# Attention scores in a hybrid decoder layer: both products with 128 rows, a second key operand, two PSUM places for the first two heads

## Chip, cores and metric

One NeuronCore of a Trainium2 chip runs the whole program. The metric is the time of one execution on the device in microseconds, the median of the runs of a kernel; three runs of the kernel before gave 3353.30, 3358.09 and 3365.49 us.

## What is computed

The program is two layers of a decoder trunk on 1024 tokens of width 1024. The change lies in the first layer's attention: 8 heads of width 64, where a query sees its own block of 256 keys and three earlier blocks at most, chosen by a gate. With 1024 tokens there are four blocks, so the three choices take in every earlier block, and the result equals causal softmax attention over all earlier keys. That is how the kernel computes it.

```
proj = h @ w_in;  q, k, v, u = split(proj)
q = rmsnorm(q, q_norm);  k = rmsnorm(k, k_norm)          # per head of 64
# block n of 256 queries: own block causal, plus top-3 of the earlier blocks
o = sum over those blocks of softmax over (own + chosen) of (q k^T / 8) @ v
m = concat([o, conformer_conv(u)]) @ w_out;  x = x + g1 * m
```

The rest (a convolution module beside the attention, a Mamba-2 mixer, two mixtures of experts, the modulation of the second layer) is untouched by the change, except that GpSimd computes a part of that modulation while the attention runs.

## The kernel before, in words

The program is written engine by engine, in blocks that end with a barrier of all engines; each engine runs its instructions in the order written, and semaphores tie them. The block of the attention (line 1245 on) holds the streams of the five engines. In it a query or a key is split into a rounded part that TensorE takes at its fast rate for 4-byte numbers ("high") and a rest ("low"), and a product of two numbers is taken as high times high plus the two mixed terms.

**Operands of a head.** `QA` (128 x 1024) has the low part of the queries in rows 0 to 63 and the high part in rows 64 to 127; `KA` has the keys the other way round, high over low. One product of `QA` and `KA` so gives both mixed terms. The high-by-high term needs the high queries in rows 0 to 63: `copy_q` (line 1281) has GpSimd copy them into `QB`. The sets of operands go round four heads (`sets`).

**Two sorts of scores.** `scores(h, qt)` (line 1322) computes, for a tile of 128 queries, the scores of all keys up to the tile, only to find each query's largest: `maxes` (line 1506) on VectorE reduces them from PSUM banks 2 and 3. Each piece of up to 512 keys takes the product of `QA` and `KA` with 128 rows (line 1330) and that of `QB` and `KA` with 64 rows (line 1332); a tile's last piece adds the causal mask (line 1334). The maxima of a head's eight tiles are transposed (`turn_max`), split into high and low, and written into rows 64 to 127 of `QB` (`high_max` on ScalarE, `low_max` on VectorE). `scores_T(h, kt)` (line 1347) then computes the scores again, transposed, for a tile of 128 keys into banks 0 and 1, with three products to a piece: `KA` and `QA` (line 1358), the 64 upper rows of `KA` and `QB` (line 1360), and `selr` and `QB` (line 1361), which adds the negated maximum. `probs` on ScalarE takes the exponential out of PSUM, and `values` (line 1366) multiplies with the values in full 4-byte precision.

**The order.** Heads 0 and 1 have their `scores` ahead of the loop over heads. There and later, a tile waits until VectorE has reduced the tile before it, since there is one place in PSUM:

```
pe.wait_ge(m_done, h * NT + S_ORDER.index(qt))
```

The loop over heads then has eight steps. In step j TensorE issues `scores_T(h, j)`, the `scores` of head h + 2 that `NEXT[j]` names, `values(h, j - 1)`, and at some steps transposes: the sums and their inverses of head h - 1 at step 1, the maxima of head h + 1 at step 2, the queries and keys of head h + 3 at steps 4 and 5 (`turn_q`, `turn_k`). Heads 6 and 7 have no scores to issue beside them. ScalarE follows with `probs`, and copies the transposed queries and keys into `QA` and `KA` (`evac_q`, `evac_k`). VectorE has `maxes`, `low_qk` (the low parts, two operations from SBUF, here at step 7 for head h + 4), `low_max`, `reciprocals` and `normed`. GpSimd norms queries and keys (`norm_qk`) and, from head to head, one block of the second layer's modulation (`ada_block`, 15 operations); waits on `qb_out` keep it from running ahead of the copies. SP loads the weights of those blocks, later the output projection's weights and x again.

Of the kernel before, what the change touches and what calls it, by code (L numbers as in the profile page):

```python
# [12 lines left out]
P = 128  # L13
SEQ = 1024
# [95 lines left out]
def build(nc, ins, out, stages):  # L110
# [25 lines left out]
    with ctx:  # L136
# [785 lines left out]
        def hybrid_phase(layer):  # L922
# [250 lines left out]
            selr, at = place("select_r", at, (P,), f32r)  # L1173
# [10 lines left out]
            sel_ready, r_ready = sem("select_rows_ready"), sem("ident_mask_rounded")  # L1184
# [3 lines left out]
            q_out, k_out, qb_out = sem("q_evacuated"), sem("k_evacuated"), sem("q_high_copied")  # L1188
# [56 lines left out]
            with nc.Block() as block:  # L1245
# [21 lines left out]
                @block.gpsimd  # L1267
                def _(pool):
                    def norm_qk(h):

                        if h > 2:
                            pool.wait_ge(qb_out, max(h - 1, 3))
                        for n in range(2):
                            r = rqk[:, n * NT * HEADS:(n + 1) * NT * HEADS].rearrange("p (t h) -> p t h", h=HEADS)
                            v = qkv[:, n, :, h * HD:(h + 1) * HD]
                            last = nc.gpsimd.tensor_tensor(v, v, bc(r[:, :, h], 2, HD), ALU.mult)
                        last.then_inc(k_scaled, 1)
                        pool.wait_ge(k_scaled, h + 1)
                        nc.gpsimd.tensor_tensor(v, v, bc(gain, 1, NT), ALU.mult).then_inc(qk_ready, 1)

                    def copy_q(h):
                        QA, QB, KA = sets[h % 4]
                        pool.wait_ge(q_out, h + 1)
                        pool.wait_ge(qk_ready, min(h + 2, HEADS) if h > 2 else 3)
# [5 lines left out]
                    for h in range(3):  # L1290
                        copy_q(h)
# [12 lines left out]
                def _(pe):  # L1304
# [17 lines left out]
                    def scores(h, qt):  # L1322
                        QA, QB, KA = sets[h % 4]
                        pe.wait_ge(k_out, h + 1)
                        pe.wait_ge(qb_out, h + 1)
                        pe.wait_ge(m_done, h * NT + S_ORDER.index(qt))
                        for b in range(0, (qt + 1) * P, HALF):
                            n = min(HALF, (qt + 1) * P - b)
                            o = ps[:, 2 + b // HALF, 0:n]
                            nc.tensor.matmul(o, QA[:, qt * P:(qt + 1) * P], KA[:, b:b + n], start=True, stop=False)  # L1330
                            diag = b + n == (qt + 1) * P
                            last = nc.tensor.matmul(o, QB[top, qt * P:(qt + 1) * P], KA[top, b:b + n], start=False, stop=True)
                            if diag:
                                last = nc.tensor.matmul(ps[:, 2 + b // HALF, n - P:n], identr, maskr, start=False, stop=True, skip_group_check=True)
# [12 lines left out]
                    def scores_T(h, kt):  # L1347
                        QA, QB, KA = sets[h % 4]
                        if kt == 0:
                            pe.wait_ge(m_lo, h + 1)  # L1350
                        pe.wait_ge(p_done, h * NT + kt)
                        keys = slice(kt * P, (kt + 1) * P)
                        for b in range(2):
# [6 lines left out]
                            nc.tensor.matmul(o, KA[top, keys], QB[top, q0:q1], start=False, stop=False)  # L1360
                            last = nc.tensor.matmul(o, selr, QB[:, q0:q1], start=False, stop=True)
# [31 lines left out]
                    pe.wait_ge(sel_ready, 1)  # L1393
# [36 lines left out]
                def _(act):  # L1430
# [7 lines left out]
                    def evac_q(h):  # L1438
                        QA, QB, KA = sets[h % 4]
# [5 lines left out]
                    def evac_k(h):  # L1445
                        QA, QB, KA = sets[h % 4]
# [3 lines left out]
                    def high_max(h):  # L1450
                        QA, QB, KA = sets[h % 4]
# [40 lines left out]
                def _(dve):  # L1492
# [8 lines left out]
                    def low_max(h):  # L1501
                        QA, QB, KA = sets[h % 4]
                        dve.wait_ge(m_hi, h + 1)
                        v.tensor_tensor(QB[last32], both(6, last32), QB[last32].bitcast(f32), ALU.subtract).then_inc(m_lo, 1)

                    def maxes(h, qt):
                        dve.wait_ge(s_done, h * NT + S_ORDER.index(qt) + 1)
                        v.tensor_reduce(nmax[:, h, qt:qt + 1], both(2)[:, 0:(qt + 1) * P], X, ALU.max, negate=True).then_inc(m_done, 1)
# [11 lines left out]
                    v.tensor_scalar(selr, ones, selcol, None, ALU.mult).then_inc(sel_ready, 1)  # L1520
                    low_qk(0)
                    low_qk(1)
                    for h in range(2):
                        for qt in S_ORDER:
                            maxes(h, qt)
                        if h == 0:
                            low_qk(2)
                    low_max(0)
                    low_qk(3)
                    for h in range(HEADS):  # L1530
                        for j in range(NT):
                            if j == 1 and h:
                                reciprocals(h - 1)
                            if j == 2 and h:
                                normed(h - 1)
                            if j == 4 and h + 1 < HEADS:
# [4 lines left out]
                            if j == 7 and h + 4 < HEADS:  # L1541
                                low_qk(h + 4)
# [659 lines left out]
```

## Time and profile before

| what | value |
|---|---|
| median of three runs | 3358.09 us (3353.30 to 3365.49) |
| the profiled execution's own time | 3363.21 us |
| its span, first to last instruction | 3361.2 us |
| mean granted TensorE clock over the span | 0.901 of full speed |
| TensorE matmuls busy | 2761.3 us, 82% |
| VectorE, ScalarE, GpSimd busy | 1665.1, 1160.1, 939.4 us |
| attention block | from 430.3 to about 801 us of the span |

The profile is of one execution. Matmuls are pipelined and their ends are modelled, so the distance between the starts of two matmuls says more than a busy time. PE is TensorE's matmuls, PEld its weight loads, DVE is VectorE, ACT ScalarE, POOL GpSimd. A granted clock of 1.00 is 2.4 GHz, 0.50 is 1.2 GHz.

### The profile page before, as it was taken

The numbers are of one execution on the slowest core, as the hardware profiler recorded it, in microseconds if no ns is written. First come the engines' busy times: TensorE is split into PE (matmuls) and PEld (weight loads), VectorE is DVE, ScalarE is ACT, GpSimd is POOL, SyncE is SP. The second block draws the span as 40 slices with busy tenths as digits, with TensorE's granted clock in tenths as the row PEclk, the third lists the DMA queues.
The fourth block names the chain that finished last, engine by engine and source line by source line (L and its number), as shares of the span: only waits on it lengthen the run. The fifth ranks groups of instructions, "written<-read, shape, count | busy, mean of one in ns | idle before, by whom it ended". The sixth has DMA issues, their size and how long they took to land. (4 is left out here: it accounts for less than half of the span.)

```text
span 3361.2 us, 39639 instructions
## 1 busy us (share of the span) xinstructions
PE 2761.3 (82%) x13086; PEld 1943.1 (58%) x13087; DVE 1665.1 (50%) x1832; ACT 1160.1 (35%) x1510; POOL 939.4 (28%) x746
## 2 busy tenths in 40 slices
PE   2599659999857988993599999999999858998882
PEld 1489534554356878882545545544545458887772
DVE  6488722221236566564324535435435533557676
ACT  0412212221025555451213414315225313546563
POOL 0132043554603232232004315215215201223233
PEclk9899857999958999995599999999999959999996
DMA  8411001133217666664031121110111024558686
GB/s 373 138 50 38 0 29 41 57 132 103 78 60 291 219 255 259 228 223 165 2 102 25 51 62 25 56 56 28 53 57 38 0 79 148 206 198 304 247 308 223
DMA packets 96044, 420.66 MB, mean 125 GB/s; under 512 B 10560, under 2 KB 27456, under 8 KB 67808
## 3 DMA queue, kind: packets, MB, share of 16 engines
q1 hardware_dynamic: 77088, 343.17, 28.6%
q0 software_dynamic: 18880, 76.55, 6.4%
q8 instruction: 38, 0.62, 0.1%
q14 instruction: 38, 0.31, 0.0%
HBM read 379.19 MB, written 48.89 MB: 127 GB/s over the span
## 5 line engine op out<-in xcount | busy, mean ns | idle before, releaser
L194 PE MATMUL ps<-w_low,x_high 128*128 128x256 f32 x1504 | 439.1, 292 | 22.5 <-DVE x_low L821 21.6
L811 DVE TENSOR_TENSOR w_low<-w_raw,w_high 128x2048 fp32r<-128x2048 f32 x160 | 410.7, 2595 | 49.7 <-ACT w_high L754 49.5
L195 PE MATMUL ps<-w_high,x_low 128*128 128x256 f32 x1504 | 428.7, 285 | 0.0
L196 PE MATMUL ps<-w_high,x_high 128*128 128x256 f32 x1504 | 428.3, 285 | 0.0
L754 ACT CAST w_high<-w_raw 128x2048 fp32r<-128x2048 f32 x192 | 362.8, 1907 | 140.5 <-DMA w_raw<-in_experts 139.2
L1779 PE MATMUL ps<-work 128*128 128x512 f32 x768 | 335.8, 596 | 13.0 <-DMA work<-in_ssm_xbc 9.5
L194 PEld LDWEIGHTS ps<-w_low,x_high 128*128 128x128 f32 x1504 | 292.0, 194 | 40.8 <-issue 34.1
L1918 POOL TENSOR_SCALAR work<-work,small 128x256 f32<-128x256 f32 x128 | 167.2, 1306 | 497.5 <-DMA work<-acs_rows 266.9
L195 PEld LDWEIGHTS ps<-w_high,x_low 128*128 128x128 f32 x1504 | 292.0, 194 | 0.6
L196 PEld LDWEIGHTS ps<-w_high,x_high 128*128 128x128 f32 x1504 | 291.4, 194 | 0.0
L1779 PEld LDWEIGHTS ps<-work 128*128 128x128 f32 x768 | 144.9, 191 | 189.7 <-issue 179.7
L1842 PE MATMUL ps<-work 128*128 128x512 f32 x512 | 235.2, 619 | 22.8 <-ACT work L1965 22.7
L1811 PE MATMUL ps<-work 128*128 128x512 f32 x512 | 225.4, 593 | 1.0 <-ACT work L1946 1.0
L194 PE MATMUL ps<-w_low,hidden_high 128*128 128x512 f32 x376 | 162.5, 432 | 70.4 <-DVE hidden_low L831 70.4
L672 POOL TENSOR_TENSOR w_low<-w_raw,w_high 128x2048 fp32r<-128x2048 f32 x30 | 143.9, 4797 | 217.8 <-ACT w_high L754 217.8
L1077 DVE SCALAR_TENSOR_TENSOR work<-work,mix x120 | 192.2, 1602 | 21.7 <-DVE work L1077 21.0
L1842 PEld LDWEIGHTS ps<-work 128*128 128x128 f32 x512 | 100.3, 199 | 155.4 <-issue 130.5
L679 POOL DMA_DIRECT2D yrows<-work x47 | 27.1, 576 | 496.2 <-DVE work L851 375.6
L1811 PEld LDWEIGHTS ps<-work 128*128 128x128 f32 x512 | 94.8, 190 | 109.1 <-issue 107.7
L196 PE MATMUL ps<-w_high,hidden_high 128*128 128x512 f32 x376 | 153.8, 409 | 0.0
L195 PE MATMUL ps<-w_high,hidden_low 128*128 128x512 f32 x376 | 152.8, 406 | 0.0
L2037 DVE TENSOR_TENSOR work<-ps,gate 128x512 f32<-128x512 f32 x64 | 44.3, 692 | 203.5 <-PE ps L1842 203.5
(364 smaller groups left out, 5223.6 us busy)
## 6 DMA issues: line engine op xcount, KB each, us to landing
w_raw<-in_experts SPq DMA_DIRECT2D x192, 1024.0 KB, 6.4
work<-in_ada_w SPq DMA_DIRECT2D x6, 4096.0 KB, 18.7
work<-in_ada_w SPq DMA_DIRECT2D x96, 256.0 KB, 2.8
yrows<-work POOLq DMA_DIRECT2D x47, 512.0 KB, 3.0
work<-acs_rows SPq DMA_DIRECT2D x16, 1024.0 KB, 8.9
work<-in_ssm_xbc SPq DMA_DIRECT2D x24, 512.0 KB, 3.6
work<-in_hy_in SPq DMA_DIRECT2D x10, 1024.0 KB, 4.8
hrows<-work SPq DMA_DIRECT2D x4, 2048.0 KB, 6.6
```

Source lines behind the costliest of these rows:

```text
L194: nc.tensor.matmul(out_, lh, rl, start=start, stop=False)
L195: nc.tensor.matmul(out_, ll, rh, start=False, stop=False)
L196: return nc.tensor.matmul(out_, lh, rh, start=False, stop=stop)
L672: nc.gpsimd.tensor_tensor(wlo[:, 0], raw[:, 0], whi[:, 0].bitcast(f32), ALU.subtract).then_inc(lo_pool, 1)
L754: nc.scalar.copy(whi[:, q], raw[:, slot[q]]).then_inc(hi_first if q == 0 else hi_last if q == 5 else hi_done, 1)
L811: nc.vector.tensor_tensor(wlo[:, q], raw[:, slot[q]], whi[:, q].bitcast(f32), ALU.subtract).then_inc(lo_done, 1)
L1077: st.link(nc.vector.scalar_tensor_tensor(y, u, w, y, ALU.mult, ALU.add))
L1779: last = nc.tensor.matmul(ps[:, (c % 2) * 2 + h], w[:, k], hT[:, k, h * HALF:(h + 1) * HALF], start=(k == 0), stop=(k == KD - 1))
L1811: last = nc.tensor.matmul(ps[:, 1 + a], hT[:, k, t * P:(t + 1) * P], zw[:, k], start=(k == 0), stop=(k == KD - 1))
L1842: last = nc.tensor.matmul(ps[:, 6 + h], gT[a][:, k], ow[:, k, h * HALF:(h + 1) * HALF], start=(k == 0), stop=(k == GT - 1))
L1918: nc.gpsimd.tensor_scalar(mt[b][:, hh, 0:CHUNK], rbc[:, hd], acg[:, c * TPC, hd:hd + 1], 0.0, ALU.subtract, ALU.min)
L2037: v.tensor_tensor(tq, ps[:, 6 + h], gate[:, 0, h * HALF:(h + 1) * HALF], ALU.mult).then_inc(o_read, 1)
```

## The change

Each head gets a second key operand, `KB`: the high keys in rows 0 to 63, and in rows 64 to 127 a pattern that is 1 in rows 64 and 96 and 0 elsewhere. The high-by-high product now takes `QB` and `KB` with all 128 rows. In `scores` the lower rows of `QB` are zeros, so the extra rows add nothing; in `scores_T` they hold the maximum and the pattern picks it, so the product with `selr` is dropped and a piece takes two products instead of three. VectorE writes the second parts: eight fills of 64 x 1024 ahead of the heads, then per head `second_parts` (a copy into `QB`, a copy into `KB`, and from head 4 on a fill with zeros). GpSimd's `copy_q` and its waits on `qb_out` go. The scores of heads 0 and 1 alternate between banks 0 and 1 and banks 2 and 3, so that a tile waits for the tile two before it. `scores_T` of a head first waits for all maxima of the next. `low_qk(h + 3)` moves to step 2.

```diff
-            tk, _ = place("k_split", WORK + SEQ, (NT, 2, HD), f32r)
+            tk, kb_at = place("k_split", WORK + SEQ, (NT, 2, HD), f32r)
+
+            for n in range(4):
+                KB, kb_at = place(f"h{n}KB", kb_at, (SEQ,), f32r)
+                sets[n].append(KB)
...
-                        if h > 2:
-                            pool.wait_ge(qb_out, max(h - 1, 3))
...
-                        nc.gpsimd.tensor_copy(QB[top], QA[low].bitcast(f32)).then_inc(qb_out, 1)
...
-                            pool.wait_ge(qb_out, min(h + 3, HEADS))
                             ada_block(pool, h)
-                            pool.wait_ge(aacc_ready, h + 1)
-                        if h + 3 < HEADS:
-                            copy_q(h + 3)
...
-                        pe.wait_ge(m_done, h * NT + S_ORDER.index(qt))
+                        n_ = h * NT + S_ORDER.index(qt)
+                        if n_ < 2 * NT:
+                            s_bank = 2 if n_ % 2 else 0
+                            if n_ > 1:
+                                pe.wait_ge(m_done, n_ - 1)
+                        else:
+                            s_bank = 2
+                            pe.wait_ge(m_done, n_)
...
-                            last = nc.tensor.matmul(o, QB[top, qt * P:(qt + 1) * P], KA[top, b:b + n], start=False, stop=True)
+                            last = nc.tensor.matmul(o, QB[:, qt * P:(qt + 1) * P], KB[:, b:b + n], start=False, stop=True)
...
                         if kt == 0:
                             pe.wait_ge(m_lo, h + 1)
+                            pe.wait_ge(m_done, min(h + 2, HEADS) * NT)
...
-                            nc.tensor.matmul(o, KA[top, keys], QB[top, q0:q1], start=False, stop=False)
-                            last = nc.tensor.matmul(o, selr, QB[:, q0:q1], start=False, stop=True)
+                            last = nc.tensor.matmul(o, KB[:, keys], QB[:, q0:q1], start=False, stop=True)
...
+                    def second_parts(h):
+                        QA, QB, KA, KB = sets[h % 4]
+                        dve.wait_ge(q_out, h + 1)
+                        if h > 3:
+                            v.tensor_scalar(QB[low], ones[low, 0:1].to_broadcast([HD, SEQ]), 0.0, None, ALU.mult)
+                        v.tensor_copy(QB[top], QA[low].bitcast(f32))
+                        dve.wait_ge(k_out, h + 1)
+                        v.tensor_copy(KB[top], KA[top].bitcast(f32)).then_inc(qb_out, 1)
...
-                    v.tensor_scalar(selr, ones, selcol, None, ALU.mult).then_inc(sel_ready, 1)
+                    for n in range(4):
+                        v.tensor_scalar(sets[n][3][low], ones[low, 0:1].to_broadcast([HD, SEQ]), selcol[low], None, ALU.mult)
+                        v.tensor_scalar(sets[n][1][low], ones[low, 0:1].to_broadcast([HD, SEQ]), 0.0, None, ALU.mult)
                     low_qk(0)
+                    second_parts(0)
                     low_qk(1)
+                    second_parts(1)
...
+                            if j == 2 and h and h + 3 < HEADS:
+                                low_qk(h + 3)
...
-                            if j == 7 and h + 4 < HEADS:
-                                low_qk(h + 4)
+                            if j == 7 and h + 3 < HEADS:
+                                second_parts(h + 3)
```

Three places show the new order. First TensorE at the start of the loop over heads: head 0's first transposed scores (`h0KA`, `h0QA`, `h0QB`) and, among them, the scores of head 2. Before:

```order
L1358 MATMUL ps<-h0QA_2438,h0KA_2440 128x512
L1360 MATMUL ps<-h0QB_2439,h0KA_2440 128x512
L1361 MATMUL ps<-h0QB_2439,select_r_2457 128x512
L1363 MATMUL ps<-ident_r_2455,mask_r_2456 128x128
L1358 MATMUL ps<-h0QA_2438,h0KA_2440 128x512
L1360 MATMUL ps<-h0QB_2439,h0KA_2440 128x512
L1361 MATMUL ps<-h0QB_2439,select_r_2457 128x512
L1330 MATMUL ps<-h2KA_2446,h2QA_2444 128x512
L1332 MATMUL ps<-h2KA_2446,h2QB_2445 128x512
```

The same place with the change:

```order
L1354 MATMUL ps<-h0QA_2438,h0KA_2440 128x512
L1356 MATMUL ps<-h0QB_2439,h0KB_2455 128x512
L1358 MATMUL ps<-ident_r_2459,mask_r_2460 128x128
L1354 MATMUL ps<-h0QA_2438,h0KA_2440 128x512
L1356 MATMUL ps<-h0QB_2439,h0KB_2455 128x512
L1325 MATMUL ps<-h2KA_2446,h2QA_2444 128x512
L1327 MATMUL ps<-h2KB_2457,h2QB_2445 128x512
```

The third product of a piece is gone, and the second takes its keys from `KB`; the order of the pieces is the same.

Second, VectorE at the start of the block, up to the first maxima. Before:

```order
L1518 MEMSET work 128x64
L1519 TENSOR_TENSOR small<-cst 128x1
L1520 TENSOR_SCALAR select_r_2457<-cst,small 128x128
L1498 TENSOR_TENSOR q_split_2453<-work,q_split_2453 128x8x64
L1499 TENSOR_TENSOR k_split_2454<-work,k_split_2454 128x8x64
L1498 TENSOR_TENSOR q_split_2453<-work,q_split_2453 128x8x64
L1499 TENSOR_TENSOR k_split_2454<-work,k_split_2454 128x8x64
L1508 TENSOR_REDUCE small<-ps 128x1 x8
```

With the change, from the last two of the eight fills on:

```order
L1525 TENSOR_SCALAR h3KB_2458<-cst,small 64x1024
L1526 TENSOR_SCALAR h3QB_2448<-cst 64x1024
L1492 TENSOR_TENSOR q_split_2453<-work,q_split_2453 128x8x64
L1493 TENSOR_TENSOR k_split_2454<-work,k_split_2454 128x8x64
L1505 CAST h0QB_2439<-h0QA_2438 64x1024
L1507 CAST h0KB_2455<-h0KA_2440 64x1024
L1492 TENSOR_TENSOR q_split_2453<-work,q_split_2453 128x8x64
L1493 TENSOR_TENSOR k_split_2454<-work,k_split_2454 128x8x64
L1505 CAST h1QB_2442<-h1QA_2441 64x1024
L1507 CAST h1KB_2456<-h1KA_2443 64x1024
L1512 TENSOR_REDUCE small<-ps 128x1 x8
```

The low parts of head 0 stand behind the fills, and the low parts of head 1 and the first maxima behind the copies of heads 0 and 1.

Third, VectorE in the loop, at the end of head 1 and the beginning of head 2, with the change:

```order
L1498 TENSOR_TENSOR h2QB_2445<-ps,h2QB_2445 32x1024
L1512 TENSOR_REDUCE small<-ps 128x1 x3
L1504 TENSOR_SCALAR h0QB_2439<-cst 64x1024
L1505 CAST h0QB_2439<-h0QA_2438 64x1024
L1507 CAST h0KB_2455<-h0KA_2440 64x1024
L1512 TENSOR_REDUCE small<-ps 128x1
L1516 RECIPROCAL small<-ps 128x8
```

Where the low parts of a later head stood before, the fill and the two copies for head 4 (the sets go round) stand now, ahead of the first maxima of head 4.

## Rows read from the trace of the kernel before

**Rows 1.** The page's 40 slices of 84 us: TensorE busy, granted clock, in tenths.
```profile
PE   2599659999857988993599999999999858998882
PEclk9899857999958999995599999999999959999996
```
**Rows 2.** Busy time by window, from the block's start to the last head.
```profile
core 0: us, PE busy (x) PEld busy (x) DVE busy (x) ACT busy (x) POOL busy (x), PEclk, DMA share, GB/s
430.30:451.40 21.10, 7.51 (x33) 6.34 (x33) 6.36 (x7) 5.71 (x9) 12.77 (x11) 0.50 0.15 51
451.40:512.30 60.90, 42.04 (x90) 22.97 (x88) 14.56 (x19) 6.31 (x9) 24.78 (x22) 0.50 0.12 39
512.30:557.40 45.10, 43.15 (x123) 22.05 (x123) 8.59 (x11) 9.39 (x13) 3.61 (x4) 0.73 0.00 0
557.40:594.90 37.50, 35.62 (x140) 19.94 (x140) 11.62 (x13) 9.96 (x15) 22.06 (x20) 0.95 0.20 63
707.00:742.90 35.90, 33.99 (x127) 18.16 (x127) 8.71 (x11) 7.35 (x11) 32.56 (x29) 0.95 0.38 118
742.90:796.30 53.40, 51.56 (x182) 26.32 (x180) 4.07 (x5) 13.48 (x20) 0.00 (x0) 0.87 0.36 142
```
**Rows 3.** GpSimd after the attention block: start, duration, idle before and its releaser.
```profile
801.78 2.16 POOL L1223 TENSOR_TENSOR work<-work,pcol 128x512 f32<-128x512 f32 x2 [59.92 <-ACTq L1551]
```
**Rows 4.** Timeline of TensorE in loop 1 at the high clock.
```profile
575.40 0.45 PE L1358 MATMUL ps<-h1QA,h1KA 128*128 128x512 f32 x1
575.78 0.18 PEld L1360 LDWEIGHTS ps<-h1QB,h1KA 64*128 64x128 f32 x1 [0.24 <-issue]
575.78 0.49 PE L1360 MATMUL ps<-h1QB,h1KA 64*128 64x512 f32 x1
...
576.20 0.50 PE L1361 MATMUL ps<-h1QB,select_r 128*128 128x512 f32 x1
576.31 0.19 PEld L1330 LDWEIGHTS ps<-h3KA,h3QA 128*128 128x128 f32 x1
576.53 0.40 PE L1330 MATMUL ps<-h3KA,h3QA 128*128 128x512 f32 x1
...
576.86 0.50 PE L1332 MATMUL ps<-h3KA,h3QB 64*128 64x512 f32 x1
...
577.29 0.33 PE L1330 MATMUL ps<-h3KA,h3QA 128*128 128x128 f32 x1
```
**Rows 5.** Timeline of TensorE in the second layer's experts, 128 rows throughout.
```profile
3153.67 0.39 PE L195 MATMUL ps<-w_high,hidden_low 128*128 128x512 f32 x1
3153.67 0.19 PEld L196 LDWEIGHTS ps<-w_high,hidden_high 128*128 128x128 f32 x1
3153.89 0.39 PE L196 MATMUL ps<-w_high,hidden_high 128*128 128x512 f32 x1
```
**Rows 6.** VectorE by line in the attention: count, busy us and mean ns.
```profile
L1508 DVE TENSOR_REDUCE small<-ps 128x1 f32<-128x1024 f32 (+3 forms) x64 | 48.5, 758 | 178.8 <-PE ps L1334 178.8
L1499 DVE TENSOR_TENSOR k_split<-work,k_split 128x512 fp32r<-128x512 f32 x8 | 9.9, 1236 | 0.0
```
**Rows 7.** Waits of TensorE in the attention: us in total, times, longest.
```profile
PE ps L1330 <- DVE small L1508: 24.9, 26, 1.4
```
**Rows 8.** Timeline of the block's start: GpSimd and VectorE.
```profile
430.31 2.07 POOL L1276 TENSOR_TENSOR work<-work,small 128x512 f32<-128x512 f32 x2 [96.56 <-POOLq L1092]
...
431.42 1.05 DVE L1520 TENSOR_SCALAR select_r<-cst,small 128x128 fp32r<-128x128 f32 x1
```
**Rows 9.** By form: VectorE's nearest operation to a fill; GpSimd's copy into `QB`.
```profile
L384 DVE TENSOR_SCALAR work<-x,small 128x1024 f32 x16 | 11.3, 749 | 3.0 <-DVE small L377 2.1 <-DMA hrows<-work 0.8
...
L1286 POOL CAST h0QB<-h0QA 64x1024 fp32r<-64x1024 f32 x2 | 2.1, 1035 | 14.3 <-issue 14.1
```
**Rows 10.** ScalarE by form in the loop over heads: largest exponential, copy of the sums.
```profile
L1460 ACT ACTIVATE probs<-ps 128x1024 f32<-128x1024 f32 x8 | 8.2, 1024 | 18.1 <-PE ps L1361 18.1
L1466 ACT COPY work<-ps 65x1024 f32<-65x1024 f32 x8 | 8.0, 1006 | 5.3 <-PE ps L1375 5.3
```

More of the change, by code:

```diff
@@ L1183, in hybrid_phase @@
             qk_ready, k_scaled = sem("qk_normed"), sem("k_normed")
-            sel_ready, r_ready = sem("select_rows_ready"), sem("ident_mask_rounded")
+            r_ready = sem("ident_mask_rounded")
             q_turned, k_turned, m_turned = sem("q_transposed"), sem("k_transposed"), sem("max_transposed")
@@ L1187, in hybrid_phase @@
             qk_hi, qk_lo = sem("qk_high"), sem("qk_low")
[L1188 removed]
+            q_out, k_out, qb_out = sem("q_evacuated"), sem("k_evacuated"), sem("second_parts_ready")
             m_hi, m_lo = sem("max_high"), sem("max_low")
@@ L1279, in norm_qk @@
                         nc.gpsimd.tensor_tensor(v, v, bc(gain, 1, NT), ALU.mult).then_inc(qk_ready, 1)
[L1281 to L1284, printed above, removed]
-                        nc.gpsimd.tensor_copy(QB[top], QA[low].bitcast(f32)).then_inc(qb_out, 1)
                     for h in range(3):
                         norm_qk(h)
-                    for h in range(3):
-                        copy_q(h)
                     norm_qk(3)
@@ L1438, in evac_q @@
                     def evac_q(h):
-                        QA, QB, KA = sets[h % 4]
+                        QA, QB, KA, KB = sets[h % 4]
                         act.wait_ge(q_turned, h + 1)
@@ L1445, in evac_k @@
                     def evac_k(h):
-                        QA, QB, KA = sets[h % 4]
+                        QA, QB, KA, KB = sets[h % 4]
                         act.wait_ge(k_turned, h + 1)
@@ L1450, in high_max @@
                     def high_max(h):
-                        QA, QB, KA = sets[h % 4]
+                        QA, QB, KA, KB = sets[h % 4]
                         act.wait_ge(m_turned, h + 1)
@@ L1501, in low_max @@
                     def low_max(h):
-                        QA, QB, KA = sets[h % 4]
+                        QA, QB, KA, KB = sets[h % 4]
                         dve.wait_ge(m_hi, h + 1)
                         v.tensor_tensor(QB[last32], both(6, last32), QB[last32].bitcast(f32), ALU.subtract).then_inc(m_lo, 1)
+                    def second_parts(h):
+                        QA, QB, KA, KB = sets[h % 4]
+                        dve.wait_ge(q_out, h + 1)
[4 more added lines that the diff above has]
+                        v.tensor_copy(KB[top], KA[top].bitcast(f32)).then_inc(qb_out, 1)
                     def maxes(h, qt):
                         dve.wait_ge(s_done, h * NT + S_ORDER.index(qt) + 1)
-                        v.tensor_reduce(nmax[:, h, qt:qt + 1], both(2)[:, 0:(qt + 1) * P], X, ALU.max, negate=True).then_inc(m_done, 1)
+                        n_ = h * NT + S_ORDER.index(qt)
+                        v.tensor_reduce(nmax[:, h, qt:qt + 1], both(0 if n_ < 2 * NT and n_ % 2 == 0 else 2)[:, 0:(qt + 1) * P], X, ALU.max, negate=True).then_inc(m_done, 1)
                     def reciprocals(h):
@@ L1527, in _ @@
                             low_qk(2)
+                            second_parts(2)
                     low_max(0)
```

9 lines of the change are left out of this document (3 added, 6 removed).

## The prediction

> **What bounds the kernel now.** I read the page's slices first [rows 1]: the attention block is slices 5 to 9, TensorE is nearly full there, and in slice 5 the granted clock is 0.5, so the low one of the two levels, 1.2 GHz. Next the windows [rows 2]. Before the scores TensorE hardly works (7.51 of 21.1 us). The scores of heads 0 and 1 take 60.9 us with 42.04 busy, all at the low clock. Loop 0 takes 45.1 us at 0.73, loops 1 to 5 between 37.5 and 35.9 us (first and last shown, five in all) at 0.95, loops 6 and 7 together 53.4 us at 0.87. In every loop TensorE is busy for all but 2 us, and no other engine for more than a third, GpSimd apart; GpSimd is through some 60 us before the block ends [rows 3]. So the loops last as long as TensorE's stream, and time taken out of it comes off the kernel as long as no wait replaces it. Third the timeline of that stream [rows 4], by the distance between starts. A product of 512 columns ahead of one with 64 rows takes 0.38 or 0.33 us, the 64-row one 0.42 or 0.43: its weight load starts only when its own turn comes, and TensorE idles 0.24 us ahead of it. Where 128 rows follow 128, the load starts under the product before (576.31 under 576.20). In the experts, with 128 rows throughout, a product of 512 columns takes 0.22 us and every load is hidden [rows 5].
>
> **The transposed scores.** A piece of 512 columns takes 575.40 to 576.53 = 1.13 us in three products [rows 4]; two at the experts' pace take 0.44. That saves 0.69. A head has 12 pieces, six of 512 columns, two each of 384, 256 and 128; in these the dropped product is shorter by the missing columns at 2.4 GHz, so they save 0.64, 0.58 and 0.53. Sum for a head: 6 x 0.69 + 2 x 1.75 = 7.6 us, for eight heads 61 us.
>
> **The scores in the loops.** A piece now takes 576.53 to 577.29 = 0.76 us [rows 4], then 0.44: 0.32 each, 12 to a head, six heads: 23 us.
>
> **Heads 0 and 1 ahead of the loop.** Each tile now waits for the maxima of the one before; 26 such waits cost TensorE 24.9 us [rows 7], about half of them here. With two places TensorE works on a tile while VectorE reduces the last, and VectorE becomes the chain: its 14.56 us of this window [rows 2], four copies at about 1.5, the first tile of each head (2176 columns, 1.8 us at 1.2 GHz), and three rounds of transposes with a ScalarE copy each (about 2.6; a copy of such size takes 1.01 [rows 10]): 14.6 + 6 + 3.6 + 7.8 = 32 us for 60.9. That saves 29 us. At least 14, if TensorE keeps its 42 us and only the waits go; at most 37, if the copies hide and the clock rises. I take 29, as the reductions are measured [rows 6]: 48.5 us over 8 heads, 6.1 a head.
>
> **The fills.** Eight fills of 64 x 1024 now stand ahead of the low parts of head 0, on which the first transposes wait, and so everything does. Nothing covers them: TensorE has no work yet. The nearest operation alone is 749 ns [rows 9]. But the fill that goes, of 128 columns only, took 1.05 us, up to the end of GpSimd's running operation (430.31 and 2.07 for two) [rows 8], so a fill can cost up to 0.75 + 1.04 = 1.8. Eight make 6 to 14.4 us, less the 1.05. GpSimd runs its norming without a pause then, so I go near the upper end, and with the low parts delayed likewise take 12; bounds 3 and 15, the lower if VectorE's present wait for ScalarE covers a part.
>
> **Copies on VectorE.** GpSimd loses eight copies of 1.035 us [rows 9]; it is through early anyway, so that is worth nothing. VectorE gets two copies and a fill at step 7 and is at a third of a loop [rows 2], so their own time is covered. What hangs on them: the first scores of the next head wait for the key copy, which waits for ScalarE's copy of the keys at step 6; behind the waiting copy stand the next maxima. While GpSimd is busy each of the five operations from SBUF (with the two low parts, 1236 ns now [rows 6]) can wait for one of GpSimd's, 1.04. Of these 5 us a loop I expect 1.5 to reach TensorE in the four loops that have them all: 6 us; bounds 0 and 21.
> The Trainium skill, "SBUF — State Buffer", section "SBUF: two separate sides", speaks against this part of the change: a VectorE operation in a two-port mode or with two SBUF inputs and a GpSimd operation exclude each other for a whole instruction. The fill's 1.05 us agree. If by that rule every one of them waited its full turn and all of it reached TensorE, the sum would fall by 15 us to the third rival below.
>
> **New waits in the loops.** With half the score work gone, less lies under ScalarE: between the first transposed scores and the transposes of the sums stand an exponential of 1.02 and a copy of 1.01 us [rows 10], and the key transposes wait for a copy of the queries. The two waits on maxima at steps 3 and 4 stay. I put 2 us a loop, 16 in all; below nothing is excluded, above 4 a loop (both ScalarE rows twice), 32. The added wait of the transposed scores on all maxima of the next head costs nothing: these end at step 5 of the loop before.
>
> **Loop 0** ran 7.6 us over loop 1 at a lower clock [rows 2]. A denser stream should rise earlier: 4 back, between 0 and 7.6.
>
> **Sum.** 61 + 23 + 29 + 4 - 12 - 6 - 16 = 83 us. The profiled execution took 3363.2 us (span 3361.2 and 2 around it), so 3280 for such a one; the median of the runs lies 5.1 below it, at 3358.1: **3275 us**.
>
> **Rivals.**
> *More goes than that*: the copies hide, the fills run beside GpSimd's pauses, the clock stays high: 61 + 23 + 37 + 7.6 - 5 - 4 = 120, so 3238. For it: the stream gets denser everywhere. Against: fills and maxima hang on engines that the change does not quicken.
> *The rows are not what delays the loads.* Then the second product stays as slow, and only the third goes: 0.33 at 512 columns [rows 4], less in shorter ones, 3.3 a head, 27 in all, with 14 ahead of the loop, less 12, 6 and half of the new waits: 15 us, 3343. Against it: both orders stand in one step, and only the 64-row neighbours show the idle 0.24.
> The skill's "TensorE: Matmul & The Clock Gate", section "LDWEIGHTS (loading the stationary operand)", says that a load goes by columns and a 32-row one takes as long as one of 128 rows. By it alone 64 rows would cost no more than 128, which is this rival; the loads' own times agree (0.18 and 0.19 us), their starts do not.
> *The lock on VectorE costs more*: 15 us in the loops and 10 ahead of them: 58 us gained, 3300. For it: GpSimd, no longer held back, works through the first half of the block.
> *Slower, by the clock.* If the new waits let TensorE's clock fall to 1.2 GHz for most of each loop, its 35.6 - 11.4 = 24.2 us become 48, with waits 51 for 37.5: 5 x 13.5 = 68, with 6 in loop 0 and 9 in the last two, less 2 ahead of them, 81 us slower: 3439. It decides from where about half of a loop's work runs at the low clock (24.2 x 1.47 + 2 = 37.5); now the granted clock is 0.95 there. For it: loops 6 and 7, without scores, already show 0.87. Against: columns come closer together.
>
> **How the numbers follow.** The forecast gets 0.55, more gain 0.17, the lock 0.15, the rows 0.06, slower by the clock 0.04; 0.03 is for a change that moves nothing, because something else ends the block. The range holds the forecast with its bounds and reaches to the first and the third rival: 3240 to 3308. A difference under 0.3%, 10 us, can't be told from none: every gaining case is above it, so faster 0.93, same 0.03, slower 0.04.
>
> **What would show it.** Right: products of 512 columns 0.22 us apart, no idle time before loads of the scores; loops 1 to 4 near 28 us (37.5 - 11.4 + 2), 6 and 7 near 21 each; the scores of heads 0 and 1 in about 32 us; the first transposes about 12 us later. Wrong: 64-row-like gaps of 0.4 us; a granted clock well under 0.9 in the loops; TensorE waiting on the key copies of VectorE; GpSimd last in the block.

## The result, and the profile after

The changed kernel takes 3238.26 us, median of four runs (3235.79 to 3245.88), against 3358.18 (3353.30 to 3365.49) for the kernel before, run beside it: a ratio of 0.9645, 95% interval 0.962 to 0.967. That is 120 us faster. The forecast was 3275, with a range from 3240: the direction is right, the size is a third too small, and the time lies 1.7 us below the range, on the first rival's 3238, which the range was meant to reach and stops 2 us short of.

The two lines of the page that answer to [rows 1]; a slice is 81 us now.

```profile
PE   2499738997579989936899999999999659998872
PEclk8799869999589999966899999999999859999996
```

The windows of the changed kernel that answer to [rows 2], in the same columns: from the block's start, the scores of heads 0 and 1, loops 0 to 7.

```profile
430.00:460.00 30.00, 7.48 (x32) 6.31 (x33) 20.62 (x17) 5.70 (x9) 29.10 (x21) 0.50 0.17 54
460.00:488.70 28.70, 18.97 (x90) 15.43 (x88) 17.55 (x23) 6.34 (x9) 27.08 (x24) 0.86 0.35 101
488.70:514.50 25.80, 23.11 (x111) 15.94 (x111) 12.22 (x13) 9.23 (x13) 24.41 (x21) 0.93 0.37 109
514.50:540.30 25.80, 23.42 (x128) 16.16 (x129) 13.61 (x17) 9.86 (x15) 24.49 (x20) 1.00 0.32 95
...
618.00:641.40 23.40, 21.44 (x113) 14.79 (x113) 9.16 (x12) 7.22 (x10) 0.00 (x0) 1.00 0.00 1
641.40:658.20 16.80, 15.89 (x80) 9.76 (x81) 2.65 (x3) 7.11 (x10) 0.00 (x0) 1.00 0.50 188
658.20:675.40 17.20, 15.43 (x74) 9.16 (x74) 1.42 (x2) 6.92 (x10) 0.00 (x0) 1.00 0.00 1
```

The reader is to see the column of the granted clock. It was 0.50, 0.73, 0.95 and 0.87 down the rows of before; now it rises to 0.86 in the scores of heads 0 and 1 and to 0.93 in loop 0, and is 1.00 in loops 1 to 7. Set against the forecast's own rows:

| stretch | before | forecast | after |
|---|---|---|---|
| block's start to the first score | 21.1 | 33 | 30.0 |
| scores of heads 0 and 1 | 60.9 | 32 | 28.7 |
| loop 0 | 45.1 | 32 | 25.8 |
| loops 1 to 4, each | 37.5 | 29.6 | 25.6 to 26.3 |
| loop 5 | 35.9 | 26.5 | 23.4 |
| loops 6 and 7 together | 53.4 | 42 | 34.0 |

(The forecast for a loop is the row of before less 7.6 and 3.8, with 2 for new waits and 1.5 for copies where it put them; in loop 0 also less 4 for the clock.) Every loop beats its forecast, so what was missed is something that all of them have.

TensorE's timeline at the start of loop 1, which answers to [rows 4], with the key copy of VectorE that the first scores wait for:

```profile
514.50 0.47 PE L1354 MATMUL ps<-h1QA,h1KA 128*128 128x512 f32 x1 [0.20 <-ACT probs L1454]
514.81 0.39 PE L1356 MATMUL ps<-h1QB,h1KB 128*128 128x512 f32 x1
515.03 0.22 PE L1358 MATMUL ps<-ident_r,mask_r 128*128 128x128 f32 x1
515.09 0.45 PE L1354 MATMUL ps<-h1QA,h1KA 128*128 128x512 f32 x1
515.38 0.40 PE L1356 MATMUL ps<-h1QB,h1KB 128*128 128x512 f32 x1
515.76 0.47 PE L1325 MATMUL ps<-h3KA,h3QA 128*128 128x512 f32 x1
```
```profile
514.20 1.46 DVE L1507 CAST h3KB<-h3KA 64x1024 fp32r<-64x1024 f32 x1 [1.35 <-ACT h3KA L1442]
```

A second product now starts 0.31 us after the first at the head's first piece, which comes out of a wait, and 0.29 us after it behind the mask product; it is through in 0.22. The forecast had 0.22 for both. Behind the mask (515.09) the first product has only 0.06 us of work ahead of it, and its partner's load comes late; so a piece of 512 columns saves some 0.6 us, not 0.69. And the key copy ends at 515.66 (514.20 + 1.46), the first product that waits for it starts at 515.76: the new wait is there, and it costs under 0.2 us because the copy comes just in time.

The waits that answer to [rows 7], and the VectorE rows at the block's start that answer to [rows 8] (first fill, last fill, the low parts that stand behind them):

```profile
PE ps L1325 <- DVE small L1512: 15.3, 21, 1.0
PE ps L1354 <- ACT probs L1454: 2.8, 7, 0.9
```
```profile
431.16 1.51 DVE L1525 TENSOR_SCALAR h0KB<-cst,small 64x1024 fp32r<-64x1024 f32 x1
...
441.80 1.75 DVE L1526 TENSOR_SCALAR h3QB<-cst 64x1024 fp32r<-64x1024 f32 x1
443.56 1.45 DVE L1492 TENSOR_TENSOR q_split<-work,q_split 128x512 fp32r<-128x512 f32 x1
```

The eight fills take 12.4 us, but ScalarE's high parts end only at 434.96, so part of it was cover: the first transposes start at 446.6 for 438.2 before, 8.4 us later, not 12.

### The profile page after: what moved, and what is told of

It is laid out like the page before. It is cut to its first block and busy times, and to the rows that moved or that the text cites. A ratio compares the mean times of both kernels' runs of the same rounds, so it can differ in the third digit from the quotient of the medians.

```text
span 3233.9 us, 39449 instructions
## 1 busy us (share of the span) xinstructions
PE 2629.0 (81%) x12990; PEld 1896.2 (59%) x12991; DVE 1699.2 (53%) x1859; ACT 1158.9 (36%) x1510; POOL 941.5 (29%) x738
## 5 line engine op out<-in xcount | busy, mean ns | idle before, releaser
L811 DVE TENSOR_TENSOR w_low<-w_raw,w_high 128x2048 fp32r<-128x2048 f32 x160 | 412.8, 2607 | 47.0 <-ACT w_high L754 46.5
L1853 PE MATMUL ps<-work 128*128 128x512 f32 x512 | 235.2, 619 | 22.9 <-ACT work L1976 22.9
```

The costliest lines, as they stand in the source:

```text
L811: nc.vector.tensor_tensor(wlo[:, q], raw[:, slot[q]], whi[:, q].bitcast(f32), ALU.subtract).then_inc(lo_done, 1)
L1853: last = nc.tensor.matmul(ps[:, 6 + h], gT[a][:, k], ow[:, k, h * HALF:(h + 1) * HALF], start=(k == 0), stop=(k == GT - 1))
```

## The experiments

Twelve kernels, each timed beside the kernel before; "the changed kernel" is 3238. Behind the attention block, where none of them edits anything, the traces take between 2546 and 2564 us (2554 in the changed kernel), counted from GpSimd's first operation there. So where two medians lie within some 10 us, the end of the block says more than they do.

**The rows, in the scores.** In `scores` the second product goes back to 64 rows:

```diff
-last = nc.tensor.matmul(o, QB[:, qt * P:(qt + 1) * P], KB[:, b:b + n], start=False, stop=True)
+last = nc.tensor.matmul(o, QB[top, qt * P:(qt + 1) * P], KB[top, b:b + n], start=False, stop=True)
```

> The changed kernel with the second product of the scores back on the upper 64 rows (the transposed scores keep their two products of 128 rows, heads 0 and 1 their two places). If the rows set whether a load is hidden, each of the 12 pieces of a head costs 0.32 us more again: in six loops 6 x 3.8 = 23 us, loops 1 to 4 at 25.8 + 3.8 = 29.6. If the granted clock follows the gaps too, the scores of heads 0 and 1 stay at 0.5 and take some 45 us for 28.7, and short stretches at 0.5 come back in the loops, about 2 us each: 23 + 16 + 10 = 49 us, so 3287. If the clock does not follow, heads 0 and 1 take some 32 us and the whole 23 + 3 = 26 us more: 3264. If the rows do not matter, 3238 and loops of 25.8.

3296.86 us, ratio 0.9816 (0.979 to 0.9841): 59 us of 120 gone, where the dearest case gave 49, for an edit that neither adds nor drops a product. Its windows, heads 0 and 1, loop 0, loop 1, and inside loop 1 the stretch of steps 3 and 4:

```profile
460.60:507.10 46.50, 39.25 (x91) 22.09 (x89) 19.04 (x23) 6.37 (x9) 43.96 (x38) 0.50 0.35 107
507.10:542.20 35.10, 33.03 (x110) 18.84 (x111) 10.48 (x13) 9.20 (x13) 33.03 (x30) 0.77 0.35 109
542.20:573.50 31.30, 29.05 (x129) 17.36 (x129) 14.55 (x17) 9.89 (x15) 29.31 (x24) 0.95 0.41 122
...
558.00:560.00 2.00, 0.99 (x5) 0.69 (x4) 0.82 (x1) 0.97 (x1) 1.92 (x3) 1.00 0.41 131
560.00:562.00 2.00, 2.00 (x7) 0.96 (x7) 1.49 (x2) 0.00 (x0) 1.58 (x2) 0.75 0.51 157
562.00:564.00 2.00, 2.00 (x6) 1.25 (x4) 0.03 (x1) 0.60 (x1) 1.92 (x2) 0.50 0.29 106
```

In front of that dip TensorE waits for the maxima of step 3 in this kernel (first row), and does so for as long in the changed kernel (second row, and under it the window behind):

```profile
559.64 0.30 PE L1325 MATMUL ps<-h3KA,h3QA 128*128 128x128 f32 x1 [1.01 <-DVE small L1512]
```
```profile
529.12 0.30 PE L1325 MATMUL ps<-h3KA,h3QA 128*128 128x128 f32 x1 [1.01 <-DVE small L1512]
```
```profile
530.00:532.00 2.00, 2.00 (x9) 1.11 (x7) 1.23 (x1) 0.51 (x1) 1.92 (x2) 1.00 0.35 119
```

The same wait of 1.01 us, in the same step: with 64-row products in the scores around it the clock drops to 1.2 GHz behind it, with 128-row products it stays at 2.4. (In loop 1 of the kernel before, the dip stands one wait later: behind the wait of 0.88 us in step 4.) Loop 1 loses 5.5 us: 3.8 forecast for the loads and some 1.6 for a dip of about 3 us. Heads 0 and 1 stay at the low clock throughout, and loop 0 starts in it.

**The rows, in the transposed scores.** `KB[top, keys]` by `QB[top]` (the same high keys that the kernel before took from `KA`) and `select_r` by all of `QB` again:

```diff
-last = nc.tensor.matmul(o, KB[:, keys], QB[:, q0:q1], start=False, stop=True)
+nc.tensor.matmul(o, KB[top, keys], QB[top, q0:q1], start=False, stop=False)
+last = nc.tensor.matmul(o, selr, QB[:, q0:q1], start=False, stop=True)
```

> The changed kernel with the transposed scores back in three products, the second on the upper 64 rows (as before the change); the scores stay as changed. If the rows set the cost and the clock holds, 7.6 us a head come back: loops 1 to 4 at 33.4, loops 6 and 7 at 24.1 each, 61 us in all: 3299. If the clock falls with the gaps, loops 6 and 7 go back to 53.4 together at 0.87 and the others show short stretches at 0.5, some 10 us more: 3309. If only the number of products counts, at 0.22 us for 512 columns, 2 us a head: 3254.

And three products again, all of 128 rows, the third with zeros in `selr`:

```diff
-last = nc.tensor.matmul(o, KB[:, keys], QB[:, q0:q1], start=False, stop=True)
+nc.tensor.matmul(o, KB[:, keys], QB[:, q0:q1], start=False, stop=False)
+last = nc.tensor.matmul(o, selr, QB[:, q0:q1], start=False, stop=True)
```

> The changed kernel with a third product in the transposed scores, of 128 rows, whose stationary tile holds zeros, so that it adds nothing. If a product of 128 rows among such costs its columns alone, 4608 a head at 0.22 us for 512 are 2.0 us a head: loops 1 to 4 at 27.8, loops 6 and 7 at 18.5, clock 1.00, 16 us in all: 3254. If every product of whatever rows costs a fixed gap as well, 0.33 us for each of 12 pieces, 4 us a head: 3270. The distance to the run with 64 rows in the second product is what the rows cost there.

3295.71 us (ratio 0.9814, 0.9797 to 0.983) and 3250.82 us (0.9686, 0.9666 to 0.9707). Loops 1 and 6, first with 64 rows in the second product, then with 128:

```profile
526.80:558.90 32.10, 30.02 (x141) 18.78 (x141) 15.80 (x17) 10.07 (x15) 30.16 (x26) 1.00 0.38 120
...
685.00:711.60 26.60, 25.66 (x93) 13.48 (x93) 2.65 (x3) 7.11 (x10) 0.00 (x0) 0.87 0.30 119
```
```profile
516.90:544.50 27.60, 25.50 (x140) 18.23 (x140) 13.36 (x16) 9.94 (x15) 25.99 (x22) 1.00 0.33 105
...
652.90:672.00 19.10, 18.16 (x93) 11.80 (x93) 2.65 (x3) 7.11 (x10) 0.00 (x0) 1.00 0.44 166
```

Loop 6 holds the same 93 matmuls in both and takes 26.6 us against 19.1. So a third product costs 1.9 us a head when its neighbours have 128 rows (the 2.0 of its columns), and 6.3 with 64 rows in the second one while the clock holds. In loops 6 and 7 the clock does not hold, and 3.4 more go there; loop 0, at 0.81 for 0.93, loses 4 more.

The run with 64 rows here also limits what the scores showed. Its loop 1 has the same wait of 1.01 us, and the clock behind it stays at 1.00:

```profile
545.75 0.30 PE L1326 MATMUL ps<-h3KA,h3QA 128*128 128x128 f32 x1 [1.01 <-DVE small L1514]
```
```profile
546.00:548.00 2.00, 2.00 (x9) 0.89 (x8) 1.52 (x2) 0.00 (x0) 1.92 (x2) 1.00 0.69 250
```

So 64-row products somewhere in a loop are not enough for a dip. In loop 6 the dip comes behind a wait of 0.90 us for an exponential; the changed kernel waits 0.89 us at that place, and its clock stays at 1.00.

Why a load beside a 64-row product starts late stays open: its duration is 0.18 us for 0.19. The Trainium skill, "TensorEngine Tiling (Array Packing)", section "Key Properties", says that a change of tiling mode drains TensorE; the 0.24 us in [rows 4] for which the weight loads stand idle would agree, if 64 rows count as another mode, which no run here tells.

**The second place.** Heads 0 and 1 get one place again, banks 2 and 3 in `scores` and in `maxes`:

```diff
-if n_ < 2 * NT:
-    s_bank = 2 if n_ % 2 else 0
-    if n_ > 1:
-        pe.wait_ge(m_done, n_ - 1)
-else:
-    s_bank = 2
-    pe.wait_ge(m_done, n_)
+s_bank = 2
+pe.wait_ge(m_done, n_)
```

> The changed kernel with one PSUM place for the scores of heads 0 and 1, so that each tile waits for the maxima of the one before. If the second place carries the gain ahead of the loop, their scores take 55 to 61 us again for 28.7 and the clock stays at 0.5: about 3268. If the products of 128 rows carry most of it, the reductions (14.6 us) come one after another with the products (2 x 4.0 us at 2.4 GHz, 2 x 8 at 1.2) and about 14 waits of a us less what they hide: 36 to 42 us, 3247 to 3252, the lower if the clock is high there without the second place, the upper if it stays at 0.5. The loops stay at 25.8 in either case.

3257.03 us (0.9689, 0.967 to 0.9708), 19 us more and between the two cases. The window of the scores of heads 0 and 1:

```profile
459.00:507.00 48.00, 27.48 (x91) 21.54 (x89) 18.45 (x23) 6.39 (x9) 45.30 (x40) 0.54 0.34 104
```

The stretch is 19.3 us longer, the loops are as in the changed kernel. TensorE does the same products in 27.48 us for 18.97, since the clock hardly rises: the place is worth 11 us of waits and 8 of clock. Four kernels make a square for this stretch: 62.0 (64 rows, one place: the next run; 60.9 in the kernel before), 46.5 (64, two), 48.0 (128, one), 28.7 (128, two). Each half gains 14 or 15.5 us alone, both 33. The 4 left over are most likely the clock, which is 0.50, 0.50 and 0.54 in the first three and 0.86 in the last.

**The transposed scores alone.** 64 rows in the scores and one place, both edits above together:

> The changed kernel with the second product of the scores on 64 rows and with one place: of the change, only the two passes of the transposed scores with what they need (fills, copies by VectorE) are left. The scores of heads 0 and 1 take 60 us as before the change, where the run with 64 rows and two places took 46.5; the rest is as in that run: 3297 + 14 = 3311, so 47 us of the 120 come from this part alone. If that part's gain is the 61 us that the forecast put on it, less fills of 8, 3305 or less.

3312.21 us (0.9859, 0.9838 to 0.988), as expected: 47 us for this part with its fills and copies. Taken off the whole change, where the fills stay, it is worth 57; the 8.9 us by which the fills lengthen the block's start close most of that gap. (By the block's ends the two figures are 45 and 63, and half of the gap stays open.) What is left of the 120, 74 us, comes from the 128 rows of the scores with the second place, though these drop no product.

**The copies twice.** In each head both copies are done a second time, into a place that is not read, each ahead of the signal to TensorE:

```diff
 v.tensor_copy(QB[top], QA[low].bitcast(f32))
+dve.wait_ge(again, 2 * h)
+v.tensor_copy(dq[top], QA[low].bitcast(f32)).then_inc(again, 1)
 dve.wait_ge(k_out, h + 1)
+v.tensor_copy(dk[top], KA[top].bitcast(f32)).then_inc(again, 1)
 v.tensor_copy(KB[top], KA[top].bitcast(f32)).then_inc(qb_out, 1)
```

> The changed kernel with both copies of VectorE in each head done twice, the second time into a place that nobody reads: some 2.2 us more of VectorE a head, among them all that GpSimd's operations can hold up. If the copies are covered in the loops, these stay at 25.8, and only heads 0 to 2 ahead of the loop pay, where the second copy of the keys' or the queries' parts stands in the chain: about 3 us, 3241. If the time of VectorE and its waits for GpSimd reach TensorE in the loops, the waits on the key copies show at the first scores of a loop, 1 to 2.2 us in each of five loops: 5 to 11 us more, with those ahead 3246 to 3252.

3259.68 us (0.9713, 0.9694 to 0.9733): 21 us more, where the dearer case gave 14. The first scores of loop 2, and two windows behind them:

```profile
556.63 0.77 PE L1328 MATMUL ps<-h0KA,h0QA 128*128 128x512 f32 x1 [3.56 <-issue]
```
```profile
558.00:560.00 2.00, 2.00 (x9) 1.85 (x8) 1.18 (x1) 0.75 (x1) 1.84 (x3) 0.50 0.26 70
...
562.00:564.00 2.00, 2.00 (x6) 1.60 (x7) 0.31 (x2) 0.00 (x0) 1.61 (x3) 0.50 0.64 189
```

"issue" here is the wait for the key copy, which ends at 556.53. Behind it the clock stands at 0.50 until about 565, and the loop takes 33.2 us. So the wait that the forecast feared is real, has next to no slack in the changed kernel, and is paid about twice where it is long: once as itself, once by the clock. A wait of 1.58 us in loop 1 cost 2.0, at a clock of 1.00. Some 9 of the 21 us lie ahead of the loops, whose first transposed scores come at 497.5 for 488.7.

**The fills out of the way.** Two ahead of the low parts of head 0, two each ahead of the first two heads' copies, the last two in loop 0 (`fills(n)` are the two fills of set `n`):

```diff
-for n in range(4):
-    fills(n)
+fills(0)
 low_qk(0)
+fills(1)
 second_parts(0)
 low_qk(1)
+fills(2)
 second_parts(1)
...
 low_qk(3)
+fills(3)
```

> The changed kernel with the eight fills out of the way of the first low parts: two ahead of them, two each in the idle time of VectorE before the first copies, the last two in loop 0. If the fills are what delays the first transposes (438.2 before, 446.6 now), these come back to about 438.5 and the whole gains about 8 us: 3230. If the low parts would have waited for something else by then (ScalarE's high parts end at 434.96, GpSimd's operations take their turns), less: 3 to 5 us, 3234.

3229.45 us (0.9623, 0.9606 to 0.964): 8.8 us, as expected, but the trace bears out only a part. The first transposes come at 437.4 for 446.6, the first transposed scores at 481.0 for 488.7. Then the last two fills hold the first maxima of head 2, TensorE waits for these, and loop 0 takes 29.3 us at a clock of 0.88 for 25.8 at 0.93. Those scores of head 2, and GpSimd's first operation behind the block (680.20 in the changed kernel):

```profile
488.08 0.47 PE L1325 MATMUL ps<-h2KA,h2QA 128*128 128x512 f32 x1 [2.23 <-DVE small L1512]
...
678.37 2.16 POOL L1226 TENSOR_TENSOR work<-work,pcol 128x512 f32<-128x512 f32 x2 [76.67 <-ACTq L1567]
```

So the block ends 1.8 us earlier, and 7 of the 8.8 us lie behind it, where nothing was edited. The fills' delay of 8 to 9 us at the start is shown; that taking it away shortens the kernel by as much is not.

**One tile a step.** The waits of steps 3 and 4 for maxima cost 1.9 us a loop; this order has none:

```diff
-NEXT = ((7,), (6,), (5,), (4, 0), (3, 1), (2,), (), ())
+NEXT = ((7,), (6,), (5,), (4,), (3,), (2,), (1,), (0,))
```

> The changed kernel with one tile of scores in each step of a loop, in place of two in steps 3 and 4 and none in steps 6 and 7; the wait of the transposed scores for the maxima stays for head 0 alone. If the waits of the second tile in steps 3 and 4 for the maxima of the first (1.01 and 0.88 us) are all that TensorE loses in a loop, six loops gain 1.9 each: 3227. If they only give way to waits for the exponentials (less products lie between the transposed scores and the values in no step, so none is expected), 3238.

3237.97 us (0.9646, 0.963 to 0.9663): no gain (the block ends 5 us later), but not for the reason that the second case gave. No wait for an exponential stands in its list of waits in loops 1 to 5; TensorE waited for the key copies. VectorE, then TensorE at the start of loop 2:

```profile
536.12 0.29 DVE L1513 TENSOR_REDUCE small<-ps 128x1 f32<-128x128 f32 x1 [0.84 <-PE ps L1329]
536.44 1.23 DVE L1505 TENSOR_SCALAR h0QB<-cst 64x1024 fp32r<-64x1024 f32 x1
537.69 1.66 DVE L1506 CAST h0QB<-h0QA 64x1024 fp32r<-64x1024 f32 x1
539.36 1.43 DVE L1508 CAST h0KB<-h0KA 64x1024 fp32r<-64x1024 f32 x1
```
```profile
537.16 0.40 PE L1357 MATMUL ps<-h2QB,h2KB 128*128 128x512 f32 x1
540.89 0.76 PE L1325 MATMUL ps<-h0KA,h0QA 128*128 128x512 f32 x1 [3.33 <-issue]
```

The reduction of step 7 now stands ahead of the fill and both copies, and they come late. Loop 1 got shorter, 24.9 us; loops 2 to 4 took 30.4, 27.9 and 30.2 us at a clock of 0.83, 0.94 and 0.83.

**All three.** Both edits, and the transposes of heads 1 and 2 between the scores of heads 0 and 1 (VectorE's copies and low parts move with them):

```diff
-turn_q(1)
-turn_k(1)
-for qt in S_ORDER:
-    scores(0, qt)
...
+for h in range(2):
+    for i, qt in enumerate(S_ORDER):
+        scores(h, qt)
+        if i == 1:
+            turn_q(h + 1)
+        if i == 3:
+            turn_k(h + 1)
```

> The fills spread and one tile a step as in the two runs before, and the transposes of head 1 and 2 set between the scores of heads 0 and 1, so that the three rounds of transposes and their copies run under the reductions. 8 us by the fills, 11 by the steps, and of the 11.4 us from the end of the first transposes of the keys to the first scores and of the 10 us between the scores of the two heads about 10 in all: 3238 - 29 = 3209. If VectorE's reductions and copies hold the scores there instead, only the first two show: 3219.

3228.72 us (0.9617, 0.9601 to 0.9633), by the median as good as the fills alone; the block ends 10.7 us earlier than in the changed kernel. The first transposed scores came at 474.9 (481.0 there), so the transposes hide; the loops gave a part back in waits for the key copies at a clock of 0.94, and the last two fills held the first maxima of loop 0 for 2.2 us again. The expected time was missed by 20 us, by the wait that the run before had shown.

**VectorE's order.** One tile a step as above, and VectorE's part no longer in one piece at the end of step 7:

```diff
+if j == 3 and 0 < h and h + 3 < HEADS:
+    dve.wait_ge(st_done, h * NT)
+    fill_q((h + 3) % 4)
+if j == 6 and h + 3 < HEADS:
+    q_part(h + 3)
+if j == 7 and h + 3 < HEADS:
+    k_part(h + 3)
 if h + 2 < HEADS:
     for qt in NEXT[j]:
         maxes(h + 2, qt)
-if j == 7 and h + 3 < HEADS:
-    second_parts(h + 3)
```

> One tile of scores a step as before, and VectorE's part for the head three on in another order: the fill in step 3, the copy of the queries' part at the start of step 6, the copy of the keys' part ahead of the maxima of step 7. In the run with one tile a step alone the key copy came behind the fill, the query copy and a reduction, and TensorE waited 3.3 us for it at the first scores of three loops, after which the clock stood at 0.5 for some 9 us. If that order is the cause, these waits go, the clock stays at 1.00, and the 1.9 us a loop of the two waits in steps 3 and 4 come off six loops: 3227. If the copies themselves or GpSimd's turns are the cause, the waits stay: 3238.

3218.71 us (0.9589, 0.9568 to 0.961), so 19.5 us under the changed kernel where 11 were expected: the block ends 15 us earlier, loops 1 to 4 take 22.9 to 24.2 at a clock of 1.00, and 4 us lie behind the block, which the edit does not touch. The key copy of loop 2 ends at 535.4, ahead of the scores at 535.8. With the tiles of the changed kernel, this order and the copies twice:

> The tiles of scores in the steps of the changed kernel, VectorE's part in the order of the run above, and both copies done twice as in the run with the copies twice. That one lost 21.4 us: 9 ahead of the loops, 14 in loops 1 to 3 with three waits of up to 3.6 us and the low clock behind them, with 2 gained elsewhere. If the order decides, only the part ahead of the loops stays: 3247. If the time of the copies decides, 3259 as there.

3252.26 us (0.9683, 0.9663 to 0.9703), between the two cases. Waits of 1.1 to 2.0 us for the key copies stay in four loops, but the clock is 1.00 in loops 1 to 7: the order takes the two long waits, 3.56 and 3.18 us, down to 1.27 and 1.11, and behind waits of that length no low clock came.

**Together.** All three with VectorE's new order, and the last two fills in steps 2 and 3 of loop 0:

> The run of all three with VectorE's part in the early order, and the last two fills in steps 2 and 3 of loop 0. The first transposed scores at 474 us as in the run of all three (488.7 in the changed kernel), loop 0 in 24.5, loops 1 to 4 in 24 each, loops 5 to 7 as there: 25 us less than the changed kernel, 3213. If the waits at the first scores stay, 3228.

3200.83 us (0.9533, 0.9508 to 0.9558): 37 us under the changed kernel and 157 under the one before, the best of the versions here and 12 under what was expected: the first transposed scores come at 469.3, where 474 was expected, and the loops are shorter too. Two of them, 2 and 5:

```profile
515.20:538.70 23.50, 22.94 (x130) 16.25 (x129) 14.39 (x17) 10.08 (x15) 22.27 (x19) 1.00 0.33 101
...
585.40:606.10 20.70, 20.70 (x115) 14.82 (x113) 9.36 (x13) 7.23 (x10) 16.62 (x15) 1.00 0.52 153
```

TensorE is busy for all of loop 5 and all but 0.6 us of loop 2: here the stream alone sets the time.

## Why the prediction came out as it did

| term | forecast | measured |
|---|---|---|
| transposed scores | 61 | 50 (8 heads at 6.3) |
| scores in the loops | 23 | 22 (six times a loop's 11.7 less 6.3 and 1.8) |
| heads 0 and 1 | 29 | 32 |
| the clock in the loops | 4 | 25 (loop 0: 9.4; loops 1 to 5: 1.8 each; 6 and 7: 3.4 each) |
| fills | -12 | -8.9 (the block's start) |
| copies, new waits | -6, -16 | -1 to -3, inside the 22 |
| sum | 83 | about 120 |

(The 6.3 and 3.4 are the run with 64 rows in the transposed scores against the changed kernel. The 1.8 is [rows 2]: a mean of 0.95 over 37.5 us is some 3.7 us at half speed. Loop 0's 9.4 is its gain of 19.3 less 6.3 and 3.6. The new waits are read from the trace: at most 0.2 us each for the key copy, the copy of the sums and an exponential. The scores' term is what is left of a loop, with these waits already off it; so the terms add up to the block's gain by construction, and the estimate lies in how they share it.)

**Right:** that the rows decide the load and with it the pitch. Both runs with 64-row products bear it out, and the run with a third product of 128 rows shuts out its rival, that the count of products is what costs. So the rule that spoke against it (the Trainium skill, "TensorE: Matmul & The Clock Gate", section "LDWEIGHTS (loading the stationary operand)": a load goes by its columns) holds for the load's duration, 0.18 and 0.19 us; the time lay in its start. Right too that the second place leaves VectorE's reductions as the chain, and that most of the fills' time stands uncovered.

**Failed, first: the step "Loop 0", which gave the clock 4 us and only there.** [Rows 2] had the clue: 0.95 in every loop and 0.87 in the last two is low clock that a denser stream could win back, and I used it only for the rival on the slower side. The runs show the clock at 25 us in the loops: with 64 rows in the scores a dip stands behind the wait of 1.01 us, with 128 rows the same wait leaves the clock at 1.00. Which 64-row products bring a dip depends on where they stand: those of the transposed scores alone cost clock only in loops 0, 6 and 7.

**Failed, second: the steps "New waits in the loops" and "Copies on VectorE", 22 us for what cost 1 to 3.** The waits for the copy of the sums and for the exponentials show as 0.2 us each in loop 1. The mechanism of the key copies was named rightly, its price was not: it does not grow evenly with the time on VectorE but is nothing as long as the copy ends before the first transposed scores of the next head do, and then costs what the copy is late by and, behind the waits of 3.2 to 3.6 us, the clock. In loop 1 of the changed kernel the copy makes TensorE less than 0.2 us late. This is also the slower rival's mechanism; it did not come about, yet two edits of a few instructions called it up (33.2 and 30.4 us for a loop of 25.8).

**Missed by size:** the transposed scores at 7.6 a head (6.3), in part because the first product of a piece follows the short mask product or a wait and its partner starts late: 0.29 or 0.31 us for 0.22. The two failed steps left out some 40 us of gain, and this one put 11 too many.

**GpSimd's turns.** The key copy at the end of loop 4, with GpSimd done since 602, in the changed kernel:

```profile
617.76 0.69 DVE L1507 CAST h3KB<-h3KA 64x1024 fp32r<-64x1024 f32 x1 [1.37 <-ACT h3KA L1442]
```

It takes 0.69 us there and 1.46 at the start of loop 1, beside GpSimd. That agrees with the rule quoted ahead of the result (the Trainium skill, "SBUF — State Buffer", section "SBUF: two separate sides"). It hit VectorE, as the third rival said, but VectorE had the room. The first rival's terms (37, 7.6, 5, 4) are no better than the forecast's: its 120 came out by another sum.

## What to carry to other kernels

When an edit makes TensorE's stream denser, price the granted clock in every stretch that stands below 1.00, as a gain of its own: here it gave 25 us in the loops, more than the fills and copies cost. A new wait is priced by its slack, when the awaited work ends against when it is needed, and not by a share of its time. With a copy that only just makes it, look at what stands ahead of it in its engine's queue before anything else is moved: with one tile a step, reordering three instructions on VectorE was worth 19 us, as much as the second PSUM place.

## What the runs showed of the hardware

The granted clock depended on the rows of products around a wait: behind 1.01 us of waiting it fell to 0.50 with 64-row products in the scores, and stayed at 1.00 with 128-row ones there, also where the transposed scores had 64. After waits of 3.3 and 3.6 us for the key copy TensorE worked at 1.2 GHz until some 9 us later, after waits of 1.1 to 2.0 it stayed at 2.4. Loop 6 with the same 93 matmuls and the same columns ran at 0.87 with 64-row products among them and at 1.00 without. And behind the mask product of 128 columns, whose successor starts 0.06 us later, the next two products of 512 columns start 0.29 us apart, not 0.22.
